# Reordering the head of the attention pair loop on GpSimd, ScalarE and VectorE in a hybrid SSM and sparse attention block

## The edit

GpSimd makes the low part of unit `U_SSM` before the first pair's scaling instead of after pair 1's, and that of `U_SSM + 1` after pair 2's instead of after pair 3's. ScalarE takes the first exponential of pair n+2 before the first copy of compressed probabilities at n = 1, the finished outputs' high part behind the exponentials of narrow pairs, and q unit 7's high part at n = 4 instead of 6. VectorE takes pair 1's reciprocal after `cos_q(7)` and `row_max(2)`, the rope addition of unit 7 at n = 1 instead of 4, and the two halves of the low parts of q units 6 and 7 together at n = 3 and 5 instead of at 6, 7, 8 and 10.

```diff
@@ gpsimd
+            pool.wait_ge(whi_ready, U_SSM + 1)
+            low(0)
+
             for n in range(PAIRS):
...
-                if n in (1, 3):
-                    pool.wait_ge(whi_ready, U_SSM + n // 2 + 1)
-                    low(n // 2)
+                if n == 2:
+                    pool.wait_ge(whi_ready, U_SSM + 2)
+                    low(1)
@@ scalar
             for n in range(PAIRS):
                 long = [m for m in ahead[n + 1] if not narrow(m)]
+                if long:
+                    exp(long[0], 0)
                 if n == cmp_pair(0):
                     copy_cmp(0)
-                if long:
-                    exp(long[0], 0)
                 copy_turned(n)
...
-                if n % 2 == 1 and n >= 3:
-                    high_out((n - 3) // 2)
                 for m in ahead[n + 1]:
                     if narrow(m):
                         exp(m, 0)
                         exp(m, 1)
                 if n % 8 == 2 and n < 58:
                     cmp_exp(n // 8 + 1)
-                if n in (2, 6):
-                    high_q(6 + n // 4)
+                if n % 2 == 1 and n >= 3:
+                    high_out((n - 3) // 2)
+                if n in (2, 4):
+                    high_q(5 + n // 2)
@@ vector
-            def low_q(u, only=None):
+            def low_q(u):
                 for e in range(2):
-                    if only not in (None, e):
-                        continue
...
             low_q(5)
-            over_sum(1)
             cos_q(7)
             for n in range(PAIRS):
                 for m in ahead[n + 1]:
                     row_max(m)
                 for m in sums_at[n + 1]:
-                    if m >= 2:
-                        over_sum(m)
+                    over_sum(m)
                 copy_turned(n)
                 if n % 2 == 1 and n >= 3:
                     low_out((n - 3) // 2)
-                if n in (0, 4):
-                    rope_q(6 + n // 4)
+                if n < 2:
+                    rope_q(6 + n)
                 if n == 2:
                     cmp_read(1, 1)
-                if n in (6, 7, 8, 10):
-                    low_q(6 + n // 8, (0, 1, 0, 1)[(6, 7, 8, 10).index(n)])
+                if n in (3, 5):
+                    low_q(6 + n // 4)
```

## The computation

```python
o_c = softmax(q_nope @ kc) @ vc          # compressed keys, 31 blocks
o_s = softmax(q_rot @ ks) @ vs           # selected blocks
o_w = softmax(q_rot @ kw) @ vw           # window of 512
o = gate[0] * o_c + gate[1] * o_s + gate[2] * o_w
x = x + (g_ssm * y_ssm + g_att * (o @ w_attn_branch)) @ w_o
x = x + square(relu(rms_norm(x) @ w_up)) @ w_down
```

## Where the time went without the edit

| | us |
|---|---|
| median of 3 runs | 1270.78 |
| their range | 1270.12 to 1272.69 |
| own time of the profiled execution | 1270.12 |
| its span, first to last instruction | 1268.2 |
| TensorE (PE) busy in it | 1247.5 (98%) |
| VectorE (DVE) busy | 763.0 (60%) |
| ScalarE (ACT) busy | 583.8 (46%) |
| GpSimd (POOL) busy | 405.1 (32%) |

### Profiler output for the unedited kernel

How to read it: one execution, slowest core, us unless ns; L and a number is a source line. 1 busy time by engine, 2 the same in 40 slices (tenths; PEclk the granted TensorE clock), 3 DMA queues, 4 the chain that set the end, 5 groups by cost and what they waited for, 6 DMA issues and landing times.

```text
span 1268.2 us, 19195 instructions
## 1 busy us (share of the span) xinstructions
PE 1247.5 (98%) x6742; PEld 1027.1 (81%) x6742; DVE 763.0 (60%) x1353; ACT 583.8 (46%) x1016; POOL 405.1 (32%) x270
## 2 busy tenths in 40 slices
PE   9999999999999999999999999999999999999997
PEld 7887877777888888888888888888878888888885
DVE  6844887675577877787874111111048848479487
ACT  6325476666544544455443222222366345254364
POOL 3433354545333333333333444444430110201200
PEclk9999999999999999999999999999999999999999
DMA  8533410000222222222222333333453061340601
GB/s 244 157 71 68 96 39 2 1 2 2 67 68 73 77 78 71 66 83 66 66 82 75 92 100 100 99 99 124 143 181 101 19 214 33 126 138 17 208 7 66
DMA packets 172312, 108.40 MB, mean 85 GB/s; under 512 B 25220, under 2 KB 163814, under 8 KB 172262
## 3 DMA queue, kind: packets, MB, share of 16 engines
q1 hardware_dynamic: 172022, 107.65, 29.1%
q10 hardware_dynamic: 240, 0.09, 0.0%
HBM read 104.84 MB, written 2.10 MB: 84 GB/s over the span
## 4 chain that ended last, share of the span: by engine, by line
PE 87%; DVE 4%; ACT 4%; issue 2%; POOL 1%; DMA 1%; SPq 1%; DVEq 0%; ACTq 0%; POOLq 0%
PE bank L2425 21%; PE bank L2047 17%; PE bank L2434 10%; PE bank L2051 9%; PE bank L2529 8%; PE bank L2534 4%; PE bank L2270 2%; PE bank L2444 2%; PE bank L2210 2%; PE bank L2249 2%; POOL prob L851 1%; PE bank L2107 1%; PE bank L2450 1%; PE bank L2405 1%; ACT prob L1002 1%
## 5 line engine op out<-in xcount | busy, mean ns | idle before, releaser
L834 POOL TENSOR_TENSOR wlo<-raw,whi 128x1024 fp32r<-128x1024 f32 x133 | 324.7, 2441 | 706.2 <-ACT whi L1080 388.7
L1080 ACT ACTIVATE whi<-raw 128x1024 fp32r<-128x1024 f32 x96 | 101.8, 1060 | 295.8 <-PE bank L2434 160.0
L2047 PE MATMUL bank<-h_hi,whi 128*128 128x512 f32 x488 | 194.4, 398 | 0.7 <-DVE h_lo L1324 0.7
L2047 PE MATMUL bank<-h_lo,whi 128*128 128x512 f32 x488 | 190.4, 390 | 0.0
L2425 PE MATMUL bank<-h_hi,whi 128*128 128x512 f32 x384 | 150.3, 391 | 1.3 <-DVE grp L1767 0.7
L2425 PE MATMUL bank<-h_lo,whi 128*128 128x512 f32 x384 | 149.4, 389 | 0.0
L2051 PE MATMUL bank<-h_hi,wlo 128*128 128x512 f32 x488 | 120.8, 390 | 0.0
L2047 PEld LDWEIGHTS bank<-h_hi,whi 128*128 128x128 f32 x488 | 91.8, 188 | 21.1 <-DVE h_lo L1324 2.5
L1855 DVE TENSOR_TENSOR mt<-bank,sig 128x512 f32<-128x512 f32 x16 | 11.1, 691 | 161.6 <-PE bank L2434 161.6
L1747 DVE SCALAR_TENSOR_TENSOR grp<-bank,vt,grp 128x511 f32<-128x511 f32 (+2 forms) x96 | 71.8, 748 | 59.1 <-ACT grp L1104 50.1
L2051 PEld LDWEIGHTS bank<-h_hi,wlo 128*128 128x128 f32 x488 | 91.6, 188 | 19.1
(11 more groups left out here) (318 smaller groups left out, 2503.6 us busy)
## 6 DMA issues: line engine op xcount, KB each, us to landing
raw<-in_w_in SPq DMA_DIRECT2D x75, 512.0 KB, 3.8
raw<-in_w_up SPq DMA_DIRECT2D x32, 512.0 KB, 4.1
draw<-in_w_down SPq DMA_DIRECT2D x16, 1024.0 KB, 6.3
raw<-in_w_ssm_branch SPq DMA_DIRECT2D x16, 512.0 KB, 3.7
raw<-in_w_in SPq DMA_DIRECT2D x20, 256.0 KB, 3.8
raw<-in_w_attn_branch SPq DMA_DIRECT2D x8, 512.0 KB, 3.6
raw<-in_w_o SPq DMA_DIRECT2D x8, 512.0 KB, 3.7
x_sb<-in_x SPq DMA_DIRECT2D x4, 512.0 KB, 5.2
```

Of the source, the lines that this page charges most:

```text
L834: nc.gpsimd.tensor_tensor(wlo[slot][:], raw[slot][:], whi[slot][:].bitcast(F32), ALU.subtract).then_inc(wlo_ready, units)
L1080: nc.scalar.activation(whi[slot][:], raw[slot][:], ACT.Copy).then_inc(whi_ready, 1)
L2047: T.matmul(bank[slot][:], whi[slot][:, k * P:(k + 1) * P], part[:, k, :], start=(k == 0 and n == 0), stop=False)
```

## Forecast, written ahead of the run

TensorE was taken to bound the kernel; about 3.1 us lost at the pair loop's head, with the other moves fitting and some tenths possibly returned, gave 1273.8 us, range 1271.0 to 1276.0.

## Measured

| | before | changed |
|---|---|---|
| median, us (4 runs each, same chip) | 1271.11 | 1281.07 |
| range, us | 1270.12 to 1272.69 | 1280.01 to 1281.37 |
| span of the profiled execution, us | 1268.2 | 1277.1 |
| PE busy in it, us | 1247.5 | 1247.4 |
| granted TensorE clock | 0.998 | 0.998 |

A forecast was written before the change was run, and what follows sets the result against it.

The forecast's parts named there:

- TensorE sets the end, and its waits are paid in full: Attention stage: TensorE bounds it and the stage behind, so any delay at the pair loop's head is paid in full.
- GpSimd's first weight residual ahead of pair 0: Head of pair loop: 2.35 us residual from 162.90 us delays GpSimd's pair 0 to 165.3; TensorE waits some 3 us.
- The old wait of 1.3 us for a copy: Head: TensorE's wait for one copy of transposed probabilities, to be recovered because pair 3's scores run behind the transposes.
- The copy of the compressed probabilities behind pair 3's exponential: Head, ScalarE: the later 0.38 us copy holds a bank; pair 1's last transposes end at 171.5 instead of 168.44 us.
- The second weight residual lands where GpSimd has 2 us to spare: Pair loop, GpSimd: the other moved residual falls where GpSimd has 2 us to spare.
- The whole low parts of q at pairs 3 and 5 fit VectorE's lookahead: Pairs 3 and 5, VectorE: q's low parts made whole fit within its lookahead; no loss was given.
- High outputs behind the narrow exponentials can return some tenths: Narrow pairs, ScalarE: placing finished outputs' high parts behind the exponentials can win back some tenths of a us.
- the case for a faster kernel: VectorE's shorter order at pairs 6 to 10 and earlier exponentials remove 1.4 us of waits, copy hidden: 1269.8 us; chance 0.05.

## Looking back

### Why the prediction was right at the head and wrong in the sum

The forecast was 1273.8 us, 3 us slower, with 1276.0 as the upper bound. The kernel went from 1271.1 to 1281.1 us. The main cause is idle time of TensorE in the attention stage: 10.9 us of waits against 2.7 us, at three places that in the main do not cause one another. Both kernels reach the first of them, pair 0's transposes, at 163.39 us, and the whole difference of 8.9 us stands at the end of the pair loop.

- **TensorE sets the end, and its waits are paid in full: right.** The waits grew by 8.2 us and the span by 8.9 us, with the same 1247 us of work. The part that is left lies in shorter waits inside rows of transposes, such as eight of them taking 1.41 us instead of 1.04.
- **GpSimd's first weight residual ahead of pair 0: right, and about as sized.** A wait of some 3 us was forecast for pair 0's transposes; it was 2.96, with the residual taking 2.67 us instead of 2.35. The old wait of 1.3 us for a copy vanished, as forecast.
- **The copy of the compressed probabilities behind pair 3's exponential: right.** Pair 1's last transposes were forecast to end at 171.5 us and ended at 171.56. With these changes at the head alone the kernel took 1274.5 us, 3.65 us over the one before. In the trace the head costs 2.8 us where TensorE keeps its full clock. With GpSimd's order alone undone the kernel took 1279.8 us, 1.3 us less, and not the 3 us of the wait that went, because the waits for pair 0's copy (1.46 us) and for the compressed probabilities' copy (1.61 us) took the place of the one removed.
- **The second weight residual lands where GpSimd has 2 us to spare: right.** GpSimd stood still for 2.71 us behind it.
- **The clock: a term that the sum did not have, about 1 us.** With the head's changes alone TensorE's granted clock was 0.50 for some 6 us, and the head took 13.31 us against 12.33 in a kernel with the same order there whose clock stayed at 1.00.
- **"The whole low parts of q at pairs 3 and 5 fit VectorE's lookahead": wrong, 2.2 us of waits at the start of rows and 3.2 us by TensorE's dates.** They take 1.4 us each, and sums and gates of the compressed probabilities share their rounds. Behind them in VectorE's order stand the next row maximum and then the reciprocal for which GpSimd already waits; TensorE then waited 0.92 and 1.27 us. With only these low parts back in halves at pairs 6, 7, 8 and 10 the kernel took 1278.4 us, 2.7 us less, and one wait of 0.31 us was left of the two, which the trace follows back to q unit 7's high part, made by ScalarE two pairs earlier than before. The step looked at how far the scores run ahead and not at the reciprocal: that of pair n+1 stands behind the row maximum of pair n+2, and TensorE wants it one round later.
- **"High outputs behind the narrow exponentials can return some tenths": wrong in sign, 3.25 us.** An output's high part (0.28 us) behind four exponentials comes some 1.8 us later on ScalarE. Nobody needs the output itself then, but VectorE's low part of it stands ahead of two pairs' row maxima and of the reciprocals that GpSimd needs next. VectorE stood still for 2.19 us, GpSimd for 3.43 us, and TensorE for 1.62 us, once in each half of the loop. With this one position put back both waits went and the kernel took 1278.6 us, 2.5 us less.
- **The range** was built around one mechanism, with the reorderings further on taken as nearly free. Two of them together cost more than the head: 5.4 us of waits against 3.1. Of the 1.4 us of old waits that the case for a faster kernel would remove (which, taken from 1270.8 us, would give 1269.4 and not the 1269.8 named), one of 0.26 went and the others of 0.35 to 0.38 stayed.

VectorE starts nothing behind a blocked instruction, and that is what makes one of 0.28 us cost this much: from 214.77 to 216.96 us it waited for the output's high part, and the row maxima of pair 18 did not start, though by the profile TensorE had ended their scores at 215.8. The Trainium skill, TensorE: Matmul & The Clock Gate, section "Architectural detail: the array is 16× 32×32, not 1× 128×128", states that VectorE and ScalarE take their queues strictly first in, first out. The trace agrees for VectorE.

What stays open: by times the three parts come to 8.1 us (3.65 with the head's changes alone, 2.5 for the outputs' high parts, 1.9 for the parts of q), below the 10 us of the medians, and each of these times has an interval of 1.5 to 2 us on either side. In the traces nothing is missing: by the dates of its products TensorE loses 2.8 us at the head, 3.2 us at pairs 5 and 7, regains 0.4 us behind them, and loses 1.6 us at each passage: 8.8 of the 8.9 us. The profiled execution of the changed kernel took 1279.05 us at a mean clock of 0.998, the four timed ones 1280.0 to 1281.4 us, three of them at 0.996. A clock that fell behind one of the waits would do that, but the traces of those four were not kept. Also not shown is whether the low parts of q cost by being whole or by coming early.

### What to carry to other kernels

In a pipeline of engines that each work in a fixed order, ask of every moved instruction what stands behind it on its own engine and on the engine that reads its result, not only when its own result is needed: work that nobody is waiting for can still hold up what is. The lookahead to compare with is that of the shortest chain (here the reciprocal, one round ahead of TensorE), not that of the scores, which ran two rounds ahead. Here 1.4 us of work off the chain, in a round that had other extra work, cost waits; in halves of 0.7 us, later and in rounds with nothing else extra, it cost none.

### What the runs showed of the hardware

- **VectorE held up by GpSimd.** The rope addition (VectorE, two inputs in SBUF) takes 0.70 us at 168.40. Started at 172.20 in the changed kernel, during a GpSimd residual that ran from 171.95 to 174.33, it took 2.67 us, to 174.87. In the kernel before one started at 166.52 during a residual that ended at 167.56 and took 1.59 us, to 168.11. Both ended some 0.55 us after GpSimd had. The Trainium skill, SBUF — State Buffer, section "Who interferes with whom", says that a VectorE instruction with two SBUF inputs contends with a GpSimd instruction that reads SBUF, and that the shared pair of ports is an exclusive lock; both cases agree. No wait of TensorE follows from the long addition here: with it left in place and q's low parts put back, those at pairs 5 and 7 went but for 0.31 us, which has another cause.

```profile
171.95 2.38 POOL L834 TENSOR_TENSOR wlo<-raw,whi 128x1024 fp32r<-128x1024 f32 x1
172.20 2.67 DVE L1520 TENSOR_TENSOR vtmp<-vtmp,rope_to 128x512 f32<-128x512 f32 x1
```

- **The clock behind a wait.** The same waits did not always have the same price. After waits of about 3 us at the head TensorE's granted clock stayed at 1.00 in two profiled executions (the changed kernel, and the one with q's parts put back) and fell to 0.50, 1.2 GHz, for 3 to 7 us in three others. It fell, too, at the head after waits of 1.25 and 0.48 us, and behind the wait of 1.6 us at the first passage in two executions, while three others kept 1.00 there. Where it fell, scores of 0.71 us took 1.20 us. At the head that added 1.0 us (13.31 against 12.33 us), since part of it stood in the place of the wait for the copy; at the passage it added 1.5 us (8.83 against 7.33).
